# The decay of the sample states in a hybrid decoder step: from GpSimd to ScalarE

### What is the reference?

```python
def ssd_scan(x, dt, a, bm, cm, d_skip, h0, chunk):
    ...
    states = jnp.einsum('bclhn,bhcl,bclhp->bchpn', bh, decay_states, xdt)
    ...
    all_states = jnp.concatenate([h0.astype(F32)[:, None], states], axis=1)
    new_states = jnp.einsum('bhzc,bchpn->bzhpn', dchunk, all_states)
    y_off = jnp.einsum('bclhn,bchpn,bhcl->bclhp', ch, new_states[:, :-1], jnp.exp(acs))
    ...
    return y, new_states[:, -1]
```

### Which lines change?

GpSimd's product is taken out. ScalarE, behind its copy of the turned state, multiplies the four samples' columns of the unit in place in `h0`, each by its column of decays. VectorE's add now reads `h0` where it read `snew`, and takes over the wait for the store of the buffer that it writes.

```diff
-            elif what == "unit" and i < 2 * ND:
-
-                u = i
-                pool.wait_ge(sem(f"h0_loaded{u % 4}"), 16 * (u // 4 + 1))
-                if u >= 2:
-                    pool.wait_ge(sem(f"snew_stored{u % 2}"), 16 * (u // 2))
-                pool.tensor_tensor(snew[:, u % 2, :].rearrange("p (b n) -> p b n", b=4),
-                                   h0[:, u % 4, :].rearrange("p (b n) -> p b n", b=4),
-                                   spread(dec[:, u // 2, 4 * (u % 2):4 * (u % 2) + 4], ST), ALU.mult)\
-                    .then_inc(sem("h0_decayed"), 1)
...
                     act.copy(h0t[:, i % 2, :], src[:, :]).then_inc(side_read("ht", i), 1)
+                    for b in range(4):
+                        hb = h0[:, i % 4, b * ST:(b + 1) * ST]
+                        m = act.activation(hb, hb, ACT.Copy, scale=dec[:, i // 2, 4 * (i % 2) + b:4 * (i % 2) + b + 1])
+                    m.then_inc(sem("h0_decayed"), 1)
...
                         dve.wait_ge(sem("h0_decayed"), u + 1)
-                        m = dve.tensor_tensor(snew[:, u % 2, :], snew[:, u % 2, :], src[:, :], ALU.add)
+                        if u >= 2:
+                            dve.wait_ge(sem(f"snew_stored{u % 2}"), 16 * (u // 2))
+                        m = dve.tensor_tensor(snew[:, u % 2, :], h0[:, u % 4, :], src[:, :], ALU.add)
                         m.then_inc(side_read("up", u), 1)
```

### Where does the old version spend its time?

How to read it: one execution, slowest core, us unless ns; L and a number is a source line. 1 busy time by engine, 2 the same in 40 slices (tenths; PEclk the granted TensorE clock), 3 DMA queues, 4 the chain that set the end, 5 groups by cost and what they waited for, 6 DMA issues and landing times.

```text
span 2215.1 us, 42051 instructions
## 1 busy us (share of the span) xinstructions
PE 2190.0 (99%) x17098; PEld 2143.4 (97%) x17098; DVE 1182.5 (53%) x1488; ACT 827.0 (37%) x809; POOL 185.7 (8%) x246
## 2 busy tenths in 40 slices
PE   8999999999999999999999999999999999999998
PEld 8999999999999999989888889999999999999998
DVE  6554445544455556656536776555445554454554
ACT  6333233332333344245544556333323333233333
POOL 1510000000000031100000622000000000000022
PEclk9999999999999999999999999999999999999999
DMA  9765565665656567667985767666566665566553
GB/s 239 161 172 160 164 170 155 168 166 161 167 161 164 149 157 212 180 197 198 302 242 152 209 190 208 160 164 167 161 165 167 162 164 160 163 171 165 150 157 103
DMA packets 696453, 386.53 MB, mean 175 GB/s; under 512 B 18281, under 2 KB 677901, under 8 KB 695769
## 3 DMA queue, kind: packets, MB, share of 16 engines
q1 hardware_dynamic: 683464, 363.32, 59.9%
q10 hardware_dynamic: 8768, 15.77, 2.2%
q0 software_dynamic: 4112, 5.94, 1.2%
HBM read 373.86 MB, written 11.13 MB: 174 GB/s over the span
## 4 chain that ended last, share of the span: by engine, by line
PE 91%; DVE 3%; ACT 2%; DMA 2%; issue 1%; POOL 0%; ACTq 0%; SPq 0%; DVEq 0%; POOLq 0%
PE bank L917 29%; PE bank L919 29%; PE bank L918 29%; PE bank L980 2%; DVE wlo L1788 1%; DMA wraw<-ffn_w_up 1%; PE bank L1169 0%; ACT whi L1371 0%; PE bank L1034 0%; DMA xnat<-x_prompt 0%; DMA kpage<-cache_k 0%; PE bank L1118 0%; POOL mseg L838 0%; ACT ps L1490 0%; DMA out_ssd_state_sample<-snew 0%
## 5 line engine op out<-in xcount | busy, mean ns | idle before, releaser
L917 PE MATMUL bank<-xn_hi,whi 128*128 128x288 f32 x3536 | 1051.3, 297 | 5.9 <-DVE wlo L1788 3.5
L918 PE MATMUL bank<-xn_hi,wlo 128*128 128x288 f32 x3536 | 1043.1, 295 | 0.0
L919 PE MATMUL bank<-xn_lo,whi 128*128 128x288 f32 x3536 | 1039.8, 294 | 0.0
L1788 DVE TENSOR_TENSOR wlo<-wraw,whi 128x2048 fp32r<-128x2048 f32 (+3 forms) x335 | 716.9, 2140 | 395.9 <-ACT whi L1371 395.3
L1371 ACT CAST whi<-wraw 128x2048 fp32r<-128x2048 f32 (+3 forms) x335 | 593.9, 1773 | 751.8 <-PE bank L919 742.8
L917 PEld LDWEIGHTS bank<-xn_hi,whi 128*128 128x128 f32 x3536 | 662.5, 187 | 13.1 <-DVE wlo L1788 6.3
L919 PEld LDWEIGHTS bank<-xn_lo,whi 128*128 128x128 f32 x3536 | 665.9, 188 | 0.0
L918 PEld LDWEIGHTS bank<-xn_hi,wlo 128*128 128x128 f32 x3536 | 663.8, 188 | 0.2
L917 PE MATMUL bank<-h_hi,whi 128*128 128x288 f32 x1376 | 410.9, 299 | 0.0
L918 PE MATMUL bank<-h_hi,wlo 128*128 128x288 f32 x1376 | 408.7, 297 | 0.0
L919 PE MATMUL bank<-h_lo,whi 128*128 128x288 f32 x1376 | 406.8, 296 | 0.0
(11 more groups left out here) (387 smaller groups left out, 1165.8 us busy)
## 6 DMA issues: line engine op xcount, KB each, us to landing
wraw<-ffn_w_gate SPq DMA_DIRECT2D x85, 1024.0 KB, 5.9
wraw<-ffn_w_up SPq DMA_DIRECT2D x85, 1024.0 KB, 5.9
wraw<-ffn_w_down SPq DMA_DIRECT2D x64, 960.0 KB, 5.6
wraw<-w_in SPq DMA_DIRECT2D x40, 1024.0 KB, 5.8
wraw<-ffn_w_down SPq DMA_DIRECT2D x32, 832.0 KB, 5.2
wraw<-w_out SPq DMA_DIRECT2D x64, 256.0 KB, 3.4
kpage<-cache_k ACTq DMA_DIRECT2D x60, 256.0 KB, 4.2
vpages<-cache_v SPq DMA_DIRECT2D x40, 256.0 KB, 4.2
```

Source lines behind the costliest of these rows:

```text
L917: pe.matmul(out, hi, rhs_hi, start=nth == 0, stop=False)
L918: pe.matmul(out, lo, rhs_hi, start=False, stop=False)
L919: return pe.matmul(out, hi, rhs_lo, start=False, stop=nth == nk - 1)
L1788: dve.tensor_tensor(tile_ap(wlo, s, nk), tile_ap(wraw, (base + j) % LOADS, nk), tile_ap(whi, s, nk).bitcast(F32), ALU.subtract).then_inc(s ...
```

### How fast was the old version?

| | |
|---|---|
| median of 3 runs | 2214.61 us (2213.39 to 2215.57) |
| profiled execution, its own time | 2216.19 us |
| its span in the profile | 2215.1 us |
| TensorE products, busy | 2190.0 us (99%) |
| VectorE, busy | 1182.5 us (53%) |
| ScalarE, busy | 827.0 us (37%) |
| GpSimd, busy | 185.7 us (8%) |
| granted TensorE clock | 1.0 of full speed |

### Faster or slower?

Change in run time: +0.13%.

The kernel after the change took 2217.6 us (median of 20 runs, 2215.93 to 2218.73), against 2214.45 us for the kernel before, measured beside it (20 runs). The ratio is 1.0013, with a 95% interval of 1.0007 to 1.0019: slower by 1.5 to 4.2 us. The forecast was 2213.8 us, in a range of 2211.0 to 2217.2. The profiled execution after took 2218.18 us, with a span of 2216.7 us.

A forecast was written before the change was run, and what follows sets the result against it. It took TensorE to bound the kernel in the units, busy 106.25 of 112 us from 1220 to 1332 us. With 2.2 us gained and 1.3 lost, about 0.9 us less, it expected 2213.8 us, range 2211.0 to 2217.2.

The forecast's parts named there:

- 2.2 gained: Sixteen state units: some 1.2 us from VectorE's earlier add near the end, perhaps 1 us from a shorter VectorE split.
- 1.3 lost: Sixteen state units: about 0.8 us from a copy pushed back on ScalarE, half a microsecond from just-in-time weight-tile roundings.
- about 20 us in all against 52 us of idle time: ScalarE, 1220 to 1332 us: the activations add at most 1.24 us a unit, set against its idle time.
- 0.8 us for a copy near 1295 us: ScalarE nearly full from 1290 to 1296 us: earlier units' products push back the copy TensorE awaits, about 0.8 us lost.
- half a microsecond for roundings of weight tiles that come just in time: ScalarE in the units: another half microsecond lost where the rounding of a weight tile comes just in time.
- One part of it: Near the end: VectorE's add begins about 1.2 us earlier without GpSimd's product; TensorE idles 1.51 us behind; 1.2 us gained.
- The other part, about 1 us: At 1257 us: VectorE's split took 3.64 us beside GpSimd, most about 1.2; TensorE loses 1.63 us; perhaps 1 us gained.
- The other side: ScalarE: scaling ahead of each weight tile's rounding, five 1 us late for TensorE; about 2219 us; slower by over 0.2%: 0.10.

### Why was the prediction wrong?

It forecast 0.9 us less, from 2.2 gained and 1.3 lost. The kernel became 3.15 us slower, 2217.6 against 2214.45 us, and the time lies just outside the range.

**The main cause.** ScalarE's four activations per unit (1.18 us) stand ahead of the rounding of the next weight tile, in a ring where ScalarE and VectorE wait for each other: rounding on ScalarE, then the split of the tile and the `lseg` step on VectorE, then exponential, copy and scaling on ScalarE, and the next rounding. After the change a turn took 5.3 us with nothing between its steps; the same kernel without the scaling took 4.2 to 4.4 us for the same turns, and 2211.77 us in all, some 5.5 less relative to the kernel before (2.4 under it, where the change is 3.15 over). With the same 64 activations, but those of eight units moved behind the rounding, it took 2214.89, 0.3 over the kernel before: so 2.9 us of the change's loss come from their place alone. With each activation cut in two, a turn got 0.74 us longer for 0.75 us more work, and the kernel took 2228.25 us, in which slower stretches of TensorE's clock have a part.

**The step that failed: "about 20 us in all against 52 us of idle time".** The idle time of a whole stretch was taken as room for the added work. In the trace before, 33.6 of the 38.5 us that ScalarE was idle between 1236 and 1310 us were waits for VectorE, 22.0 of them in that ring, where VectorE in turn waits for ScalarE's rounding. After the change VectorE waited 19.1 us for the rounding there, against 9.8 before and 9.4 with no scaling; ScalarE still had 33.6 of the 112 us from 1220 to 1332 us idle, and the kernel was slower.

**The term that was mis-sized: the 1.3 us lost.** It had 0.8 us for a copy near 1295 us that the scaling would push back, and half a microsecond for roundings of weight tiles that come just in time. By the runs with and without scaling the loss is some 5.5 us, and it is the second part that was too small: over nine turns, from 1222 to 1277 us in the trace before, the change takes 57.07 us and the same kernel without scaling 52.10. For the copy TensorE waited 1.2 us after the change, against 0.9 before.

**The gain came out near the forecast in sum, in part by luck.** Forecast 2.2 us, measured 2.4 (the kernel without scaling against the kernel before, with an interval that just reaches no gain). One part of it was read rightly: near the end VectorE's add had waited 1.79 us for GpSimd's product, that wait is gone, and the stretch behind the nine turns fell from 38.22 to 36.33 us. The other part, about 1 us, was read from one split on VectorE that took 3.64 us; in a second trace of the kernel before it took 1.68, while three others took 2.1 to 2.3. VectorE's thirteen splits there took 20.1 and 20.0 us in the two traces of the kernel before, and 16.1 with no scaling and no GpSimd product of the units: the contention is steady, its place is not. The Trainium skill ("SBUF — State Buffer", section "Who interferes with whom") says that a VectorE instruction with two SBUF inputs contends with a GpSimd instruction that reads SBUF; these durations agree with it. How much of these 4 us reached TensorE, no run shows by itself.

**The other side was named and given too little.** The prediction's own way to a slower kernel, the scaling ahead of the rounding with five tiles a microsecond late, 2219 us, is what happened in kind. The chance for slower by over 0.2% was 0.10, since ScalarE's idle time was taken to absorb the work. The measured 0.14% still lies within 0.2%, the class that was given 0.85; it does so by the width of that class, not by the mechanism.

**What stays open.** Both profiled executions of the kernel before lie 1.7 to 2.5 us above its median. So the traces' stretches don't add up to the medians: over the units they have the change 0.7 and 1.6 us above the two traces of the kernel before, where the medians have 3.15. Another 1.0 us between the first pair of traces lies ahead of the units, behind a fall of TensorE's clock that came in one and not in the other. And of the 2.7 us between the kernel with eight units' scaling behind the rounding and the one without scaling, the traces show 1.6.

### What carries over to other kernels?

Idle time of an engine is room only if it isn't spent waiting for an engine that waits for this one. Before adding work to an engine, follow one turn of the loop over the engines; if the turn closes on itself without a gap, the work's place decides: behind the instruction that others wait for, it fills a wait; ahead of it, it is paid nearly in full in each turn (here 0.9 to 1.2 us of 1.18). When a place is good in the steady part, look at the end separately, where the same work can stand ahead of something else: moving two of the last units' scaling behind the rounding cost 2.2 us here.

### What did the runs show of the hardware?

TensorE's granted clock fell from 2.4 to 1.2 GHz for a few microseconds at a time, at places that change from run to run. In the trace after, one such fall lies between 1180.8 and 1184.2 us, ahead of all that the change touches (products on TensorE, start and length):

```profile
1179.54 0.40 PE L907 MATMUL bank<-xn_hi,whi 128*128 128x288 f32 x1 [1.86 <-DVE wlo L1782]
...
1180.70 0.30 PE L909 MATMUL bank<-xn_lo,whi 128*128 128x288 f32 x1
...
1181.04 0.44 PE L908 MATMUL bank<-xn_hi,wlo 128*128 128x288 f32 x1
...
1184.35 0.30 PE L907 MATMUL bank<-xn_hi,whi 128*128 128x288 f32 x1
```

The product takes 0.44 us at the low level and 0.29 to 0.30 at the high one; the next weight rounding starts 1.44 us later than in the trace before, and the one after it 0.99. TensorE had been idle for 1.86 us just before; the first trace of the kernel before has the same gap ahead of 1179.6 us, and no fall. Of the eight traces of this case four have it there. The kernel with each activation cut in two has a mean granted clock of 0.90 over 1236 to 1310 us, the change 1.00, so part of the 10.65 us between them is the clock, how much is open.

A fall also came behind TensorE's wait for the turned state near 1295 us, in the traces of both kernels in which the last units' scaling stood behind the rounding and that wait was longer: behind 2.52 and 2.09 us of idle time the next products, 3.65 us at the high level, took 5.12 and 5.17 us. Behind waits of 0.90, 1.23 and 1.73 us at the same place, in the first trace of the kernel before, after the change, and with the scaling of the earlier units alone behind the rounding, the clock stayed at 2.4 GHz. In those two kernels, against the change, the end lost 0.9 to 1.3 us to the longer wait and some 1.5 us to the slower products. That the wait's length brings the fall about isn't shown: the gap of 1.86 us near 1180 us came with a fall and without one.
